# Experts' down projection with stationary weights, and a scatter in quarters of a row

## The chip, the core and the metric

The kernel runs on one core of one Trainium2 chip. The metric is the device time of one execution in microseconds, from start to end. Two executions of the kernel before took 1775.67 us and 1775.62 us, a median of 1775.64 us. The core has five engines that run on their own and wait for each other through semaphores: PE (TensorE, the matrix engine), DVE (VectorE), ACT (ScalarE), POOL (GpSimd) and SP (SyncE, which here only starts transfers). Transfers between HBM and the on-chip memory (SBUF) are run by 16 DMA engines; PE writes its sums to a small second memory, PSUM, of 8 banks.

## The reference

Two encoder layers, each a mixer (Fourier and attention in the first, spatial gating in the second), a layer norm, and a mixture of experts over 512 tokens of 1024 channels. What the change touches is the mixture alone:

```python
def moe_ffn(x, router_w, router_b, w_gate, w_up, w_down, sh_gate, sh_up, sh_down):
    scores = jax.nn.sigmoid((xt @ router_w).astype(jnp.float32))
    ...                       # 8 of 64 experts per token, weights wts
    def expert_block(args):
        toks, rw, e = args
        xb = x_pad[toks]
        hb = jax.nn.silu(xb @ w_gate[e]) * (xb @ w_up[e])
        return (hb @ w_down[e]) * rw[:, None].astype(xb.dtype)
    ...
    routed = jax.ops.segment_sum(yb.reshape(P, D), row_tok, num_segments=T + 1)[:T]
    shared = (jax.nn.silu(xt @ sh_gate) * (xt @ sh_up)) @ sh_down
    return (routed + shared).reshape(B, S, D)
```

All is float32. An expert has a gate and an up matrix of 1024 x 256 and a down matrix of 256 x 1024, 1 MB each, so 3 MB of weights for one expert and 128 experts in the two layers. 512 tokens times 8 choices are 4096 rows in a layer, 64 for an expert on average.

## The kernel before, in words

Each layer's mixture is a stage of 64 expert steps. An expert has room for NB = 96 token slots; what is beyond goes through a path that is not taken unless an expert has more than 96. The 96 slots are 3 blocks (BLOCKS) of 32.

The weights go through a ring of four places of 3 MB. SP starts the loads of gate and up of expert n + 4 when PE has finished gate and up of expert n (semaphore `u_mm_e`), and the load of down when PE has finished down of that place (`down_mm`).

The tokens of an expert are gathered by POOL, four experts ahead, with three indirect DMAs (one for each block): 128 partitions, each one quarter (1 KB) of one of 32 token rows, from `xs` in HBM into `xperm`. The index of each partition comes from a table `idx4_tab`, copied into place by POOL itself (line 1549). DVE turns the gathered rows in 32 x 32 squares (line 1330, `turn_tokens`), so that the channels lie on the partitions.

PE's step for expert n (`expert_step`) is `gate_up(n)` and then `down(n - 1)`. `gate_up` is 64 matmuls, in which 64 columns of the weights are stationary and the 96 slots are the moving operand; two matmuls side by side fill both halves of the array's columns. The trace has two records for a matmul of float32. In `down`, the 96 slots of the hidden values `hT` are stationary and 512 columns of the weights are the moving operand: 4 matmuls. ACT takes the silu, DVE multiplies it with the up product into `hT`.

The result of `down`, 96 rows of 1024 in banks 4 and 5, is weighted and copied to `ysb` by DVE (first half, line 1338) and ACT (second half, line 989), both in `half_out`. POOL then adds it to the sum `acc` in HBM with one indirect DMA of 96 rows of 4 KB, which adds as it writes (line 1575, `scatter`). Since two experts can have the same token, a scatter is issued only when the one before it has landed: POOL waits for `scattered[1 - b]`. The copies to `ysb[b]` wait for the landing of the scatter before that one. Empty slots have an index out of bounds and are left out by the DMA.

POOL's order in the loop is written out by hand: the gather of expert n + 4, then the scatter of expert n. Once in four experts, DVE makes the tables of the next four: `places` (gather indices), `picks` (scatter indices and slot weights); PE gives the sums for them in `slot_table`. After the last expert, PE does the shared expert's down product, POOL waits for the last scatters (`acc_ready`), and ACT loads the sum back.

## Time and profile before

| what | value |
|---|---|
| median of 2 executions | 1775.64 us |
| the profiled execution, time / span of its instructions | 1775.76 us / 1773.8 us |
| TensorE clock granted, mean | 0.986 |
| busy: PE, PEld (weight loads), DVE, ACT, POOL | 96%, 65%, 36%, 14%, 37% |
| HBM read, written | 498.25 MB, 61.60 MB |

Times of the trace are in us from the start of the span. PE and PEld are the matmuls and the loads of stationary operands, which overlap. A DMA's "landing" is the time from its issue to the last increment of its semaphore. The expert stages run from about 267 us to 886 us (layer 0) and from about 1129 us to 1749 us (layer 1). In line numbers, L1575 is the scatter, L1554 the gather, L560 every matmul.

### The profile page before, as it was taken

To read this page: it belongs to the slowest core of one execution; us is meant where nothing else is said; L and a number is where in the kernel's file an instruction comes from. 1 tells how busy PE (TensorE), PEld (TensorE's weight loads), DVE (VectorE), ACT (ScalarE), POOL (GpSimd) and SP (SyncE) were. 2 spreads that over 40 slices of the span, in tenths; PEclk is the share of its full clock that TensorE was granted. 3 is DMA by queue.
4 is the path that set the end of the run, shared out by engine and by line. 5 is a ranking of instruction groups with operands and counts; after the bars stand their busy time and mean duration, and the time that the engine had idled before them with its cause. 6 is when DMAs were issued, how large, how long until landed. Compare 5 with 4: busy or idle time off the path is not lost.

```text
span 1773.8 us, 47940 instructions
## 1 busy us (share of the span) xinstructions
PE 1700.6 (96%) x19932; PEld 1154.6 (65%) x19933; DVE 635.9 (36%) x1294; ACT 243.6 (14%) x457; POOL 654.7 (37%) x794
## 2 busy tenths in 40 slices
PE   6999999999999999999979999999999999999994
PEld 4576467777776777777634456676777777777771
DVE  4645363332322233332264054523333233233226
ACT  0046110101110011011013012011011011011010
POOL 0200025455545555545200000545545555555440
PEclk9999999999999999999989999999999999999997
DMA  7450049999999999999572125599999999999963
GB/s 304 117 173 1 36 187 368 386 391 387 389 392 383 364 387 387 387 392 387 155 256 95 48 107 202 220 393 390 391 386 391 375 389 388 391 387 387 390 228 105
DMA packets 106725, 527.38 MB, mean 297 GB/s; under 512 B 20720, under 2 KB 23416, under 8 KB 56736
## 3 DMA queue, kind: packets, MB, share of 16 engines
q1 hardware_dynamic: 65808, 435.58, 60.4%
q0 software_dynamic: 35488, 76.62, 16.9%
q10 hardware_dynamic: 5360, 14.20, 2.2%
q8 instruction: 52, 0.85, 0.2%
q14 instruction: 17, 0.14, 0.0%
HBM read 498.25 MB, written 61.60 MB: 316 GB/s over the span
## 4 chain that ended last, share of the span: by engine, by line
PE 89%; DMA 5%; DVE 4%; issue 1%; ACTq 0%; POOL 0%; ACT 0%; DVEq 0%; POOLq 0%; SPq 0%
PE ps L560 87%; DMA sum<-work 3%; DMA xperm<-tokens,work 2%; PE ps L836 1%; PE ps L575 1%; DVE xres L1143 1%; DMA lnp<-in_ln_in_b 0%; DVE work L1247 0%; DVE work L1132 0%; DVE xres L1179 0%; DVE xres L1146 0%; DVE work L1338 0%; POOL xperm L1554 0%; PE ps L802 0%; DVE work L1330 0%
## 5 line engine op out<-in xcount | busy, mean ns | idle before, releaser
L560 PEld LDWEIGHTS ps<-work,ring 128*64 128x64 f32 x16384 | 684.0, 139 | 88.1 <-issue 84.2
L560 PE MATMUL ps<-work,ring 128*64 128x96 f32 x16384 | 708.0, 247 | 2.3 <-DVE work L1347 1.2
L560 PE MATMUL ps<-ring,work 128*96 128x512 f32 (+1 forms) x1152 | 525.1, 601 | 0.2 <-issue 0.2
L1554 POOL DMA_INDIRECT xperm<-tokens,work x384 | 395.0, 1029 | 188.6 <-POOL work L1549 106.7
L560 PEld LDWEIGHTS ps<-ring,work 128*96 128x96 f32 (+1 forms) x1152 | 180.7, 166 | 249.9 <-issue 234.5
L1575 POOL DMA_INDIRECT sum<-work x128 | 189.7, 1482 | 415.3 <-DMA sum<-work 254.4
L1347 DVE TENSOR_TENSOR work<-work,ps 128x192 f32<-128x192 f32 x128 | 45.3, 354 | 591.3 <-PE ps L560 435.7
L989 ACT ACTIVATE work<-ps,work 96x512 f32<-96x512 f32 x128 | 87.5, 684 | 767.0 <-PE ps L560 760.2
L1330 DVE STREAM_TRANSPOSE work<-xperm 128x768 f32<-128x768 f32 x128 | 124.7, 975 | 122.1 <-DMA xperm<-tokens,work 121.6
L560 PE MATMUL ps<-ring,xT 128*128 128x512 f32 (+1 forms) x384 | 154.4, 561 | 0.0
L1538 POOL DMA_DIRECT2D tokens<-xperm x8 | 4.4, 552 | 380.8 <-ACT xperm L951 380.8
L560 PE MATMUL ps<-xT,ring 128*128 128x512 f32 (+3 forms) x384 | 142.2, 528 | 0.0
L1338 DVE TENSOR_SCALAR work<-ps,work 96x512 f32<-96x512 f32 x128 | 95.0, 742 | 129.5 <-PE ps L560 129.5
L560 PEld LDWEIGHTS ps<-ring,xT 128*128 128x128 f32 x384 | 73.0, 192 | 75.7 <-issue 74.2
L560 PEld LDWEIGHTS ps<-xT,ring 128*128 128x128 f32 x384 | 71.5, 195 | 64.4 <-issue 59.6
L1549 POOL COPY work<-work 128x3 int32 (+1 forms) x128 | 87.7, 685 | 50.3 <-DVE work L1260 50.2
L560 PE MATMUL ps<-work 128*96 (+5 forms) x928 | 79.4, 255 | 13.4 <-DVE work L1247 10.2
L997 ACT ACTIVATE work<-ps 128x192 f32<-128x192 f32 x128 | 42.4, 331 | 359.0 <-PE ps L560 352.3
L560 PEld LDWEIGHTS ps<-work 128*96 128x96 bf16 (+3 forms) x928 | 62.8, 139 | 39.7 <-issue 34.5
L1247 DVE TENSOR_TENSOR work<-work,consts 128x384 bf16<-128x384 f32 x128 | 66.9, 531 | 0.1
L575 PE MATMUL ps<-consts,xres 128*128 128x128 f32 x128 | 20.4, 311 | 27.8 <-DVE xres L1146 27.8
L575 PEld LDWEIGHTS ps<-consts,xres 128*128 128x128 f32 x128 | 18.8, 197 | 33.5 <-issue 20.8
(132 smaller groups left out, 680.9 us busy)
## 6 DMA issues: line engine op xcount, KB each, us to landing
ring<-in_exp_w_gate SPq DMA_DIRECT2D x128, 1024.0 KB
ring<-in_exp_w_up SPq DMA_DIRECT2D x128, 1024.0 KB
ring<-in_exp_w_down SPq DMA_DIRECT2D x128, 1024.0 KB, 13.2
xperm<-tokens,work POOLq DMA_INDIRECT x384
ring<-in_o_w_in SPq DMA_DIRECT2D x8, 768.0 KB
sum<-work POOLq DMA_DIRECT2D x8, 512.0 KB, 9.7
tokens<-xperm POOLq DMA_DIRECT2D x8, 512.0 KB, 2.9
xperm<-sum ACTq DMA_DIRECT2D x8, 512.0 KB, 6.2
```

The costliest lines, as they stand in the source:

```text
L560: return nc.tensor.matmul(o, lhsT, rhs, start=first, stop=last)
L575: ins = nc.tensor.transpose(ps[:, 4 + (2 * tt + hf) % 4, k * P:(k + 1) * P], xres[:, tt, j::NK], ident)
L836: ins = nc.tensor.transpose(ps[:, 4 + h, c * P:(c + 1) * P], probs[:, m % 2, h, c * P:(c + 1) * P], ident)
L989: nc.scalar.activation(ysb[0:NB, b, 512:1024], ps[0:NB, bank, :], ACT.Copy, scale=w_slot[0:NB, bass.ds(m, 1)]).then_inc(y_act, 1)
L997: nc.scalar.activation(sil[:, b, :], ps[:, 2, 0:FC * NB], ACT.Silu).then_inc(silu_done, 1)
L1247: nc.vector.tensor_tensor(pick[:, b, :, :], bc(rankm[:, :, bass.ds(e, 1)], [P, NT, NB]), bc(iota.unsqueeze(1), [P, NT, NB]), ALU.is_equal) ...
L1330: nc.vector.transpose(xgT[:, b, :, :].rearrange("p j (k s) -> p k j s", s=32), xg[:, u, :, :].rearrange("p k (j f) -> p k j f", f=32)).the ...
L1338: nc.vector.tensor_scalar(ysb[0:NB, b, 0:512], ps[0:NB, bank, :], w_slot[0:NB, bass.ds(m, 1)], None, ALU.mult)\
L1347: nc.vector.tensor_tensor(hT[:, b, :, :], sil[:, b, :].rearrange("p (c s) -> p c s", c=FC), ps[:, 3, 0:FC * NB].rearrange("p (c s) -> p c ...
L1549: pool.tensor_copy(idx4_cur[:, BLOCKS * u:BLOCKS * (u + 1)], idx4_tab[:, bass.ds(n * BLOCKS, BLOCKS)]).then_inc(idx_cp, 1)
L1554: pool.indirect_dma_start(out=xg[:, u, k, :], out_offset=None, in_=xs[l].rearrange("t (a c) -> (t a) c", a=4), in_offset=bass.IndirectOffs ...
L1575: pool.indirect_dma_start(out=acc[l], out_offset=bass.IndirectOffsetOnAxis(ap=idx_cur[0:NB, u:u + 1], axis=0), in_=ysb[0:NB, b, :], in_off ...
```

## The change

The down projection is turned round. Its weights become stationary, 64 columns at a time with every eighth channel, and the 96 slots are the moving operand: 32 matmuls of 64 x 96 for an expert instead of 4 of 96 x 512. The result lies with channels on the partitions, in banks 4 and 5. DVE turns it back in squares of 32, one instruction for each bank (`turn_rows`), into `yrows`, where a partition holds a quarter (256 channels) of one slot in each of the 3 blocks. ACT multiplies by the slot's weight into `ysb`, one instruction for each block, after it has copied the block indices (`rows_out`). POOL scatters with three indirect DMAs, one for each block, of 128 partitions of 1 KB; the indices are those of the gather. All three must have landed before the next expert's scatter is issued.

The copies of indices move from POOL to ACT (`gather_index`, `rows_out`). The table `idx_tab` and the two DVE instructions that made it go. The slot weights are spread over the four quarters by 4 small matmuls for four experts (`spread_weights`), and copied out by DVE (`weights`). `choose` moves ahead of `turn_tokens` on DVE.

```diff
@@ PE, down @@
                     if not first:
                         pe.wait_ge(y_dve, n + base)
-                        pe.wait_ge(y_act, n + base)
-                    for hf in range(2):
+                    for j in range(NK):
                         for c in range(FC):
-                            ins = mm(ps[0:NB, bank + hf, :], hT[:, u % 2, c, :], d[:, c, hf * 512:(hf + 1) * 512],
-                                     c == 0, c == FC - 1)
+                            for half in range(2):
+                                ins = mm(ps[64 * half:64 * half + 64, bank + j // 4, (j % 4) * NB:(j % 4 + 1) * NB],
+                                         d[:, c, 512 * half + j:512 * half + 512:NK], hT[:, u % 2, c, :], c == 0, c == FC - 1)
+                        if j == 3:
+                            ins.then_inc(down_half, 1)
                     ins.then_inc(down_mm, 1)
...
+                def spread_weights(q):
+                    pe.wait_ge(pi_mid, 3 * q + (l * 3 * QUADS + 3))
+                    for k in range(4):
+                        ins = mm(ps[32 * k:32 * k + 32, 7, 408:408 + 4 * BLOCKS], mine32[0:NB, :], pi_spread[0:NB, :], True, True)
+                    ins.then_inc(spread_mm, 1)
@@ ACT @@
-                def half_out(m, b, first, bank=5):
-                    act.wait_ge(down_mm, m + (base + 1))
+                def rows_out(m, b, first):
+                    act.wait_ge(y_dve, m + (base + 1))
                     if not first:
-                        act.wait_ge(scattered[b], (m - b) * 8 + 16 * (l * E // 2))
-                    nc.scalar.activation(ysb[0:NB, b, 512:1024], ps[0:NB, bank, :], ACT.Copy,
-                                         scale=w_slot[0:NB, bass.ds(m, 1)]).then_inc(y_act, 1)
+                        act.wait_ge(scattered[b], (m - b) * 8 * BLOCKS + 16 * BLOCKS * (l * E // 2))
+                    nc.scalar.activation(idx_cur[:, BLOCKS * b:BLOCKS * (b + 1)], idx4_tab[:, bass.ds(m * BLOCKS, BLOCKS)], ACT.Copy)
+                    for k in range(BLOCKS):
+                        ins = nc.scalar.activation(ysb[:, b, k, :], yrows[:, b, k, :], ACT.Copy,
+                                                   scale=w_slot[:, bass.ds(m * BLOCKS + k, 1)])
+                    ins.then_inc(y_act, 1)
+
+                def gather_index(n, u):
+                    nc.scalar.activation(idx4_cur[:, BLOCKS * u:BLOCKS * (u + 1)], idx4_tab[:, bass.ds(n * BLOCKS, BLOCKS)], ACT.Copy)\
+                        .then_inc(idx_cp, 1)
...
                     nc.scalar.activation(sil[:, b, :], ps[:, 2, 0:FC * NB], ACT.Silu).then_inc(silu_done, 1)
+                    if more is not None:
+                        if u == 0:
+                            act.wait_ge(idx4_done, more + (l * QUADS + 1))
+                        gather_index(n + SLOTS, u)
                     if not (first and u == 0):
-                        half_out(n - 1, 1 - b, first and u < 3)
+                        rows_out(n - 1, 1 - b, first and u < 3)
@@ DVE @@
-                def half_out(m, b, first, bank=4):
-                    dve.wait_ge(down_mm, m + (base + 1))
+                def turn_rows(m, b, first, bank=4):
                     if not first:
-                        dve.wait_ge(scattered[b], (m - b) * 8 + 16 * (l * E // 2))
-                    nc.vector.tensor_scalar(ysb[0:NB, b, 0:512], ps[0:NB, bank, :], w_slot[0:NB, bass.ds(m, 1)], None, ALU.mult)\
-                        .then_inc(y_dve, 1)
+                        dve.wait_ge(y_act, m + (base - 1))
+                    for half, ready in ((0, down_half), (1, down_mm)):
+                        dve.wait_ge(ready, m + (base + 1))
+                        ins = nc.vector.transpose(yrows[:, b, :, :].rearrange("p k (f j) -> p k j f", j=NK)[:, :, 4 * half:4 * half + 4, :],
+                                                  ps[:, bank + half, 0:4 * NB].rearrange("p (j k s) -> p k j s", k=BLOCKS, s=32))
+                    ins.then_inc(y_dve, 1)
@@ POOL @@
                     if not first:
                         pool.wait_ge(xgT_done, n + (base - 3))
-                    if u == 0:
-                        pool.wait_ge(idx4_done, q + (l * QUADS + 1))
-                    pool.tensor_copy(idx4_cur[:, BLOCKS * u:BLOCKS * (u + 1)], idx4_tab[:, bass.ds(n * BLOCKS, BLOCKS)]).then_inc(idx_cp, 1)
                     pool.wait_ge(idx_cp, n + (base + 1))
...
                 def scatter(n, u, q, first):
                     b = u % 2
-                    if u == 0:
-                        pool.wait_ge(idx_done, q + (l * QUADS + 1))
-                    if not (first and u < 2):
-                        pool.wait_ge(scattered[b], (n - b) * 8 + 16 * (l * E // 2))
-                    pool.tensor_copy(idx_cur[0:NB, u:u + 1], idx_tab[0:NB, bass.ds(n, 1)]).then_inc(row_cp, 1)
-                    pool.wait_ge(row_cp, n + (base + 1))
-                    pool.wait_ge(y_dve, n + (base + 1))
                     pool.wait_ge(y_act, n + (base + 1))
                     if not (first and u == 0):
-                        pool.wait_ge(scattered[1 - b], (n - u) * 8 + (16 * ((u + 1) // 2) + 16 * (l * E // 2)))
+                        pool.wait_ge(scattered[1 - b], (n - u) * 8 * BLOCKS + 16 * BLOCKS * ((u + 1) // 2 + l * E // 2))
                     pool.sem_inc(pool_tick, 1)
-                    pool.indirect_dma_start(
-                        out=acc[l], out_offset=bass.IndirectOffsetOnAxis(ap=idx_cur[0:NB, u:u + 1], axis=0),
-                        in_=ysb[0:NB, b, :], in_offset=None, bounds_check=T - 1, oob_is_err=False,
-                        compute_op=ALU.add).then_inc(scattered[b], 16)
+                    for k in range(BLOCKS):
+                        pool.indirect_dma_start(
+                            out=acc[l].rearrange("t (a c) -> (t a) c", a=4),
+                            out_offset=bass.IndirectOffsetOnAxis(ap=idx_cur[:, BLOCKS * b + k:BLOCKS * b + k + 1], axis=0),
+                            in_=ysb[:, b, k, :], in_offset=None, bounds_check=4 * T - 1, oob_is_err=False,
+                            compute_op=ALU.add).then_inc(scattered[b], 16)
```

POOL's order ahead of and in the first turn of the loop (`xperm<-tokens,work` is a gather, `sum<-work` a scatter, COPY a copy of indices), before:

```order
L1549 COPY work<-work 128x3
L1554 DMA xperm<-tokens,work 128x256 x3
L1568 COPY work<-work 96x1
L1575 DMA sum<-work 608x1024
L1549 COPY work<-work 128x3
L1554 DMA xperm<-tokens,work 128x256 x3
L1568 COPY work<-work 96x1
L1575 DMA sum<-work 608x1024
```

and now:

```order
L1597 DMA xperm<-tokens,work 128x256 x3
L1612 DMA sum<-work 2432x256 x3
L1597 DMA xperm<-tokens,work 128x256 x3
L1612 DMA sum<-work 2432x256 x3
L1597 DMA xperm<-tokens,work 128x256 x3
```

The two copies for each expert have left POOL, and each scatter is three DMAs where it was one, between the same gathers.

ACT's order for the two steps ahead of its loop (128x192 is the silu, 96x512 the half of the result), before:

```order
L997 ACTIVATE work<-ps 128x192 [waits h_done,g_mm]
L989 ACTIVATE work<-ps,work 96x512 [waits down_mm]
L997 ACTIVATE work<-ps 128x192 [waits h_done,g_mm]
L989 ACTIVATE work<-ps,work 96x512 [waits scattered0,down_mm]
L1007 DMA xT<-in_sh_w_down 128x2048
```

and now:

```order
L1028 ACTIVATE work<-ps 128x192 [waits h_done,g_mm]
L1020 ACTIVATE work<-work 128x3
L1012 ACTIVATE work<-work 128x3 [waits y_dve]
L1014 ACTIVATE work<-xT,work 128x256 x3
L1028 ACTIVATE work<-ps 128x192 [waits h_done,g_mm]
L1020 ACTIVATE work<-work 128x3
L1012 ACTIVATE work<-work 128x3 [waits scattered0,y_dve]
L1014 ACTIVATE work<-xT,work 128x256 x3
L1042 DMA xT<-in_sh_w_down 128x2048
```

ACT has the index copies and the whole weighting, and its wait is now for DVE's turn (`y_dve`) instead of for PE.

## Rows read from the trace of the kernel before

**Rows 1.** The page's part 1 and 4: busy time, chain that ended last by engine.
```profile
PE 1700.6 (96%) x19932; PEld 1154.6 (65%) x19933; DVE 635.9 (36%) x1294; ACT 243.6 (14%) x457; POOL 654.7 (37%) x794
...
PE 89%; DMA 5%; DVE 4%; issue 1%; ACTq 0%; POOL 0%; ACT 0%; DVEq 0%; POOLq 0%; SPq 0%
```
**Rows 2.** Timeline of one expert step in layer 0: start, us, engine, operation, [idle before].
```profile
703.48 3.67 PE L560 MATMUL ps<-ring,work 128*96 128x512 f32 x8
...
707.08 5.51 PE L560 MATMUL ps<-work,ring 128*64 128x96 f32 x128
...
712.52 3.67 PE L560 MATMUL ps<-ring,work 128*96 128x512 f32 x8
```
**Rows 3.** Busy time in two stretches, one per layer; last the clock, DMA share, GB/s.
```profile
700.00:750.00 50.00, 50.00 (x787) 37.18 (x782) 14.04 (x28) 5.41 (x11) 27.07 (x33) 1.00 1.02 390
1450.00:1500.00 50.00, 50.00 (x759) 36.28 (x759) 14.87 (x29) 5.76 (x11) 26.67 (x33) 1.00 1.02 387
```
**Rows 4.** DMA view of 1440 to 1500 us: packets, MB, share; an issue's us to landing.
```profile
q1 hardware_dynamic: 2719, 19.83, 79.9%
...
ring<-in_exp_w_down SPq DMA_DIRECT2D x7, 1024.0 KB, 12.7
```
**Rows 5.** The same view of 1620 to 1680 us.
```profile
q1 hardware_dynamic: 2749, 20.02, 81.1%
...
ring<-in_exp_w_down SPq DMA_DIRECT2D x6, 1024.0 KB, 18.9
```
**Rows 6.** Waits of SP's queue: line, waited for, us in total, times, longest.
```profile
SPq L499 <- PE ps L560: 862.6, 124, 105.8
```
**Rows 7.** View of line 1575, the scatter: durations, idle time before it, landing.
```profile
L1575 POOL DMA_INDIRECT sum<-work x128: 1430/1485/1516, 285.1 to 1737.0; - x128
...
  DMA sum<-work: 254.4, 81
...
DMA to landing us min/median/max: 4.2/8.4/9.9
```
**Rows 8.** Chain that ended last, start of layer 1: start, us, what.
```profile
1146.23 8.90 DMA sum<-work
...
1156.14 8.05 DMA sum<-work
...
1165.18 10.09 DMA sum<-work
```
**Rows 9.** View of line 1554, the gather: durations.
```profile
L1554 POOL DMA_INDIRECT xperm<-tokens,work x384: 994/1004/1384, 255.9 to 1709.5; - x192
```
**Rows 10.** Timeline of POOL after rows 8: three gathers of one expert.
```profile
1158.69 1.06 POOL L1554 DMA_INDIRECT xperm<-tokens,work  x1 [0.85 <-POOL work L1549]
1160.05 1.01 POOL L1554 DMA_INDIRECT xperm<-tokens,work  x1 [0.30 <-issue]
1161.36 1.00 POOL L1554 DMA_INDIRECT xperm<-tokens,work  x1 [0.30 <-issue]
```
**Rows 11.** Chain, the third gather of an expert to its landing, at two places.
```profile
525.11 6.49 DMA xperm<-tokens,work
...
1191.80 8.09 DMA xperm<-tokens,work
```
**Rows 12.** Chain at layer 0's end, where no weights are loaded any more.
```profile
875.56 4.46 DMA sum<-work
...
880.99 5.05 DMA sum<-work
```
**Rows 13.** Groups by form: DVE's turn and copy, ACT's copy, PE's strided weight load.
```profile
L1330 DVE STREAM_TRANSPOSE work<-xperm 128x768 f32<-128x768 f32 x128 | 124.7, 975 | 122.1 <-DMA xperm<-tokens,work 121.6
L1338 DVE TENSOR_SCALAR work<-ps,work 96x512 f32<-96x512 f32 x128 | 95.0, 742 | 129.5 <-PE ps L560 129.5
L989 ACT ACTIVATE work<-ps,work 96x512 f32<-96x512 f32 x128 | 87.5, 684 | 767.0 <-PE ps L560 760.2 <-DMA sum<-work 6.8
...
L575 PEld LDWEIGHTS ps<-consts,xres 128*128 128x128 f32 x128 | 18.8, 197 | 33.5 <-issue 20.8 <-DVE xres L1146 12.1
```

More of the change, by code:

```diff
@@ L167, in build @@
         pick = pe_w.bitcast(BF16).rearrange("p (b t s) -> p b t s", b=4, t=NT)
[L168 to L176 removed]
+        pi = pi_w[:, 0:12].rearrange("p (e c) -> p e c", e=4)
+        pi_part, pi_wt = pi_w[:, 24:28], pi_w[:, 28:32]
+        pi_spread = pi_w[:, 32:44]
+        cnt_tab = ix_w[:, 0:E].bitcast(I32)
+        w_slot = ix_w[:, E:E + BLOCKS * E]
+        idx_f = ix_w[:, 4 * E:5 * E]
+        cnt_max = ix_w[:, 5 * E:5 * E + 1].bitcast(I32)
+        idx_cur = ix_w[:, 5 * E + 4:5 * E + 4 + 4 * BLOCKS].bitcast(I32)
+        of_idx = ix_w[:, 5 * E + 20:5 * E + 21].bitcast(I32)
+        of_f, of_w1, of_w2, of_wt = (ix_w[:, 5 * E + 21 + i:5 * E + 22 + i] for i in range(4))
         idx4_tab = ix4_w[:, 0:BLOCKS * E].bitcast(I32)
@@ L190, in build @@
         of_sil = sil_w[:, 0:FC * NB].rearrange("p (c s) -> p c s", c=FC)
-        ysb = y_w.rearrange("p (b d) -> p b d", b=2)
+        ysb = y_w[:, 0:2 * BLOCKS * 256].rearrange("p (b k c) -> p b k c", b=2, c=256)
+        of_y = y_w[:, 0:D]
+        yrows = xT_w[:, 2048:2048 + 2 * BLOCKS * 256].rearrange("p (b k c) -> p b k c", b=2, c=256)
         sh_sil = sh_w[:, 0:FC * T].rearrange("p (c t) -> p c t", c=FC)
@@ L269, in build @@
         g_mm, u_mm_e, silu_done, h_done = (sem(n) for n in ("g_mm", "u_mm_e", "silu_done", "h_done"))
-        down_mm, y_dve, y_act = sem("down_mm"), sem("y_dve"), sem("y_act")
+        down_half, down_mm, y_dve, y_act = sem("down_half"), sem("down_mm"), sem("y_dve"), sem("y_act")
+        spread_mm = sem("spread_mm")
         counts_read = sem("counts_read")
@@ L669, in moe @@
                 pick_table(0)
-                shared_in(u, 1, 6).then_inc(shg_mm, 1)
+                shared_in(u, 1, 6, 0, 2 * P)
+                spread_weights(0)
+                shared_in(u, 1, 6, 2 * P, T).then_inc(shg_mm, 1)
                 base = l * E
@@ L726, in moe @@
                     expert_step(n, n % SLOTS, n == 0, n == 1)
+                    if n % SLOTS == 1:
+                        spread_weights(n // SLOTS + 1)
                 with pe.Fori(2, QUADS - 1) as q:
@@ L730, in moe @@
                         expert_step(q * SLOTS + u, u)
+                        if u == 1:
+                            spread_weights(q + 1)
                 for u in range(SLOTS):
@@ L997, in expert_step, with quad @@
                     nc.scalar.activation(sil[:, b, :], ps[:, 2, 0:FC * NB], ACT.Silu).then_inc(silu_done, 1)
+                    if more is not None:
+                        if u == 0:
+                            act.wait_ge(idx4_done, more + (l * QUADS + 1))
+                        gather_index(n + SLOTS, u)
                     if not (first and u == 0):
-                        half_out(n - 1, 1 - b, first and u < 3)
-                def quad(q, first):
+                        rows_out(n - 1, 1 - b, first and u < 3)
+                def quad(q, first, last=False):
                     act.wait_ge(idx_done, q + (l * QUADS + 1))
                     for u in range(SLOTS):
-                        expert_step(q * SLOTS + u, u, first)
+                        expert_step(q * SLOTS + u, u, first, None if last else q + 1)
                 quad(0, True)
@@ L1009, in moe @@
                     quad(q, False)
-                quad(QUADS - 1, False)
-                half_out(E - 1, 1, False, 1)
+                quad(QUADS - 1, False, True)
+                rows_out(E - 1, 1, False)
                 overflow_act(act, l)
@@ L1314, in moe @@
                 shared_mul(0)
+                weights(0)
                 for b in range(4):
@@ L1352, in expert_step @@
                     if not (first and u == 0):
-                        half_out(n - 1, 1 - b, first and u < 3)
+                        turn_rows(n - 1, 1 - b, first and u < 3)
                 def quad(q, first=False, last=0):
@@ L1361, in between, with chosen @@
                                 slot_table(q + 1)
+                            if u == 2 and last < 2:
+                                weights(q + 1)
+                        def chosen():
                             if last < 1:
                                 choose(q * 4 + (8 + u), u, False, q + 2)
-                        expert_step(q * SLOTS + u, u, last < 2 or u < SLOTS - 2, first, between)
+                        expert_step(q * SLOTS + u, u, last < 2 or u < SLOTS - 2, first, chosen, between)
                 turn_tokens(0, 0, 0)
```

62 lines of the change are left out of this document (31 added, 31 removed).

## The prediction

> **What bounds the kernel now.** I read the page's busy shares and chain first. PE is busy 96% of the span and has 89% of the chain [rows 1], which looks like a kernel that any saving on PE shortens. A busy PE is not yet a PE that nothing else keeps pace with, so I looked at one expert step in the timeline and then at the two things that run beside it, the DMA engines and POOL's scatters.
>
> The timeline gives PE's own pace. From the start of one down product to the start of the next are 712.52 - 703.48 = 9.04 us, 3.60 us of them (703.48 to 707.08) down, the rest 5.44 us gate and up [rows 2]. The granted clock there is 1.00, the higher level of 2.4 GHz, and PE has no gap [rows 3].
>
> The same stretches show the DMA engines at a share of 1.02 and 387 to 390 GB/s [rows 3]: their packets fill all of the time. How fast do weights arrive then? In 60 us of layer 1 the weights' queue moves 19.83 MB [rows 4] and 20.02 MB [rows 5]; an expert has three loads of 1024 KB, 3.15 MB, so that is 6.3 to 6.4 experts, one in **9.5 us**. PE takes one in 9.04. PE is thus slightly faster than its supply, and lives on the lead that the four ring places give at the start of a layer; the landing time of a down load grows from 12.7 to 18.9 us between the two stretches [rows 4, 5], which is the lead being used up. SP does wait for PE to free places, 862.6 us in all [rows 6]; that says only that the loads are asked for late enough to queue up, not that the engines have time left.
>
> POOL's scatters are the third chain. A scatter may start only when the one before has landed; it lands 8.4 us after its issue in the median, and 81 of 128 scatters found POOL waiting for that landing [rows 7]. At the start of layer 1 these landings are the chain that ended last: 1146.23 + 8.90 = 1155.13, and the next scatter starts at 1156.14, 1.0 us later [rows 8]. So the scatters' own pace is 8.4 + 1.0 = **9.4 us**. What was measured from the first scatter of a layer to its 64th: (880.99 - 285.1) / 63 = 9.46 us in layer 0 [rows 7, 12], (1737.0 - 1146.23) / 63 = 9.38 us in layer 1 [rows 7, 8]. Three chains, PE 9.04, scatter 9.4, weights 9.5, lie within half a microsecond of each other, and PE is the shortest.
>
> **The change part by part.** *PE's down product.* 32 matmuls of 64 x 96 take the place of 4; gate and up are 64 of just this form in 5.44 us [rows 2], so down takes 2.72 instead of 3.60 us: 0.88 us less for each expert, 113 us over 128 if PE alone set the pace. The weights are now read with a step of 8 elements; the kernel's transposes of `xres` load with that step already, 197 ns for 128 columns [rows 13], so I add nothing; PE would have 0.4 us and more of cover to the next chain anyway. The four `spread_weights` matmuls for four experts lie under the same cover; PE's wait for DVE there comes two steps after DVE began the table.
>
> *DVE and ACT.* DVE loses a copy of 0.74 us and gains two turns of 384 elements, half of the gather's turn of 0.975 us [rows 13]: 1.0 us, or 1.4 if reading PSUM costs as in the copy that goes. ACT loses 0.68 us and gains three copies of 256, between half of 0.684 and all of it [rows 13], and two tiny ones: 1.5 to 2.5 us. In 50 us the two were busy 14 to 15 and 5 to 6 us [rows 3], so per step of 9 us both stay far below it. The result is ready some 1.5 us later than before. Behind ACT's new wait for `y_dve` stands the silu of the next expert but one, which is due only when gate is done, 2.7 us after down ends. Cover of all this: the wait for the landing of the last scatter. If that cover were gone, it would be a later start of each scatter and not a slower pace.
>
> *POOL's copies.* They and their waits lie between the scatter's issue and its landing, where POOL sits idle 254 us in all for the landing [rows 7]. Taking them away gains nothing.
>
> *The scatter.* This is the term that decides. The next scatter now waits for three landings, and POOL issues the three one after the other. Issuing a DMA of 128 rows of 1 KB takes 1.00 us, with 0.30 us between two, as for the gathers [rows 9, 10]. The scatter's 1.485 us is for 96 rows of 4 KB that add [rows 7], 15.5 ns a row against the gather's 7.8; I take the gather's, whose row size and row count are the new ones, and keep 15.5 x 128 = 1.98 us as the other end. The third DMA is so issued 2 x 1.3 = 2.6 us after the first (4.6 at the other end). Its landing under load: the third gather of an expert lands 6.49 to 8.09 us after its issue [rows 11], the old scatter after 8.4 us [rows 7]. A piece of the scatter has the shape of the gather and the adding of the scatter; I take 7.0 us, ends 6.4 and 8.9. The pace of the scatters is then 1.0 + 2.6 + 7.0 = 10.6 us.
>
> That exceeds the weights' 9.5, so the DMA engines get some air: they are then full for 90% of the time. A lone scatter without weights beside it landed after 4.46 us [rows 12] instead of 8.4; a tenth of the difference of 3.9 is 0.4, and with the load of the shorter cycle 0.3 remain: **10.3 us**.
>
> How this reaches PE: ACT may refill `ysb` only when the scatter two before has landed, and its silu stands behind that; within three experts PE waits for it. POOL's gathers of the next tokens move 2.6 us back behind the scatters, but they are four experts ahead. POOL is busy 6 x 1.3 + 1.0 = 8.8 of the 10.3 us, not the bound yet.
>
> *Bytes and packets.* The bytes are the same; there are six more completion steps an expert. I charge the DMA engines 0.05 us, which the longer cycle covers; without that cover it is the 9.55 of the first rival.
>
> **The sum**, against the profiled execution (span 1773.8, time 1775.8; the median of the runs is 1775.6). A layer has 60 intervals under load and 3 at the end, where the ring is empty: 1.0 + 2.6 + 4.5 = 8.1 us. 60 x 10.3 + 3 x 8.1 = 642 us, against 595.9 and 590.8 before: 46 + 51 us. The last scatter lands 2.6 + 4.5 = 7.1 us after its start instead of 5.05 [rows 12], 2 us more in each layer. Together 46 + 51 + 4 = 101 us, so 1775.8 + 101, about **1877 us**.
>
> **The rivals.** *The pieces overlap (same).* If a third piece lands no later than the one large scatter did, 8.4 us after the first issue, the weights are the bound: 60 x 9.55 + 3 x 8.1 = 597, which is 1 + 6 us, with the tails some 10 us: 1786 us. PE's spare 0.9 us could catch up the stalls that the chain shows, so this case runs from 1755 to 1800. For it: small pieces are done sooner on each engine. Against: the third gather alone needs 6.4 us and more from its issue. The Trainium skill, page "DMA: Bandwidth & Descriptors", section "Anatomy of one DMA — SWDGE (gpsimd) path", fits a DMA at about 2.0 us plus its bytes over 436 GB/s; by that, an estimate, a piece of 128 KB lands in 2.3 us, the train in 4.9, and this rival would hold. The row of 8.4 us under load speaks against that rule here. The same page, section "Rules for kernel authors", advises to put many small transfers into one large one, which speaks against the change.
>
> *Adding costs by the row (much slower).* With 1.98 us an issue the third piece starts 4.6 us after the first, and lands perhaps 8.0 after that: 13.6 us, with a third of the load gone about 12.7. 60 x 12.7 + 3 x 11 = 795, or 199 + 204 + 10 us more: 2190 us. For it: 15.5 against 7.8 ns a row. Against: if the old row of 4 KB counted as two units, 192 units of 7.7 ns fit it as well, and a new row would be one.
>
> *The other side: PE's gain comes through.* If the DMA engines can give an expert in less than 8.2 us, and the pieces land as early as in the first rival or earlier, PE sets the pace at 8.16 us and the time is 1776 - 113 = 1663 us; half of it, for a supply at 8.6, is 1720. It decides at a supply under 9.04 us an expert. For it: SP waits for PE. Against: the share of 1.02, and the landing time that grows while SP waits.
>
> **How the numbers follow.** My forecast, a pace of 9.8 to 11.5 us (1815 to 2020 us), gets 0.62; the costly rows 0.16; the overlap 0.17; PE's gain 0.05. What this kernel's measurement can tell from no change is taken as 2%, 1740 to 1811 us. So faster 0.05, same 0.17, slower 0.78. The range of 1780 to 2090 us leaves out PE's gain, half of the overlap case, and the upper part of the costly rows.
>
> **What would show it.** Right: the scatter line shows three times as many issues of about 1.0 us; POOL's idle time before them is for landings; first scatter to 64th takes about 640 us; matmuls have gaps before gate and up, with DVE or ACT as releaser; the DMA share falls to about 0.9. The PE step is right if down takes 2.7 us without gaps. Wrong: landings of the third piece under 5.5 us at a DMA share of 1.0 (overlap), an issue near 2 us (costly rows), or weights above 400 GB/s with PE still without gaps (PE's gain).

## The result: 273 us slower, and the profile after

The changed kernel took 2048.99 us, the median of two runs (2046.28 and 2051.70). Against 1775.64 us that is a ratio of 1.154, with a 95% interval of 1.150 to 1.158: 273 us more, where 101 were forecast. The direction was right and the time lies in the range given, but the loss is 2.7 times as large as the sum said; the range reached that far only because it took in part of the rival with the costly rows. The profiled run is the one of 2051.7 us. Where two runs of one kernel lie more than 1.5% apart, as in experiment 5, the longer one is left aside.

From the page of the changed kernel, whose span is 2049.7 us: busy time of each engine, what the DMA engines moved, and the queue of POOL's transfers (packets, MB, share of 16 engines).

```profile
PE 1796.3 (88%) x27388; PEld 1547.8 (76%) x27389; DVE 743.4 (36%) x1422; ACT 340.4 (17%) x963; POOL 1020.0 (50%) x794
...
DMA packets 147701, 527.75 MB, mean 257 GB/s; under 512 B 37104, under 2 KB 72568, under 8 KB 97696
...
q0 software_dynamic: 76448, 76.73, 18.7%
```

PE fell from 96 to 88% of a longer span. The bytes are the same (527.38 MB before), but POOL's queue has 76,448 packets; on the page of before it has 35,488, of 76.62 MB.

The scatter's line in the changed kernel: shortest, median and longest issue in ns, first and last start, then POOL's idle time before it.

```profile
L1612 POOL DMA_INDIRECT sum<-work x384: 1541/1561/1751, 286.5 to 2016.4; - x192
...
  DMA sum<-work: 188.0, 61
  issue: 170.5, 307
```

An issue takes 1.56 us, not the 1.00 us of [rows 9] that the sum took. POOL's timeline shows what that makes of one interval, from a scatter's first piece to the next scatter's (start, us, engine, operation, idle before it and what ended it):

```profile
706.22 1.61 POOL L1612 DMA_INDIRECT sum<-work  x1 [2.80 <-DMA sum<-work]
708.14 1.57 POOL L1612 DMA_INDIRECT sum<-work  x1 [0.30 <-issue]
710.02 1.55 POOL L1612 DMA_INDIRECT sum<-work  x1 [0.30 <-issue]
711.87 1.07 POOL L1597 DMA_INDIRECT xperm<-tokens,work  x1 [0.30 <-issue]
...
716.97 1.61 POOL L1612 DMA_INDIRECT sum<-work  x1 [1.38 <-DMA sum<-work]
```

The train of three takes 710.02 - 706.22 = 3.80 us, and from the last piece's issue to the next scatter pass 6.95 us, landing and hand-over together: 10.75 us. This is one of the shorter intervals. In layer 1 the first scatter starts at 1286.33 and the 64th at 2012.73:

```profile
1286.33 1.62 POOL L1612 DMA_INDIRECT sum<-work  x1 [4.73 <-ACT work L1014]
...
2012.73 1.54 POOL L1612 DMA_INDIRECT sum<-work  x1 [2.40 <-issue]
```

That is 726.4 / 63 = **11.53 us** an expert, against 9.38 before: 2.15 us more, and 126 such intervals make 271 of the 273 us. Other intervals are longer than that. On average 11.53 - 3.80 = 7.73 us pass from the last piece's issue to the next scatter. The waits of the changed kernel name it (engine, line, what was waited for, us in total, times, longest):

```profile
ACT work L1012 <- DVE xT L1379: 922.2, 125, 14.7
DVE work L1370 <- DMA xperm<-tokens,work: 655.4, 119, 12.5
...
POOL sum L1612 <- DMA sum<-work: 188.0, 61, 7.1
...
PE ps L566 <- DVE xT L1379: 172.2, 57, 8.6
```

DVE's wait for gathered tokens, 121.6 us before [rows 13], is 655.4 us. The turn of the rows (L1379) stands behind it on DVE, ACT waits for that turn, and so does PE, whose banks it empties. One place in the timeline, all engines:

```profile
621.94 1.15 POOL L1597 DMA_INDIRECT xperm<-tokens,work  x1 [0.30 <-issue]
...
629.91 0.98 DVE L1370 STREAM_TRANSPOSE work<-xperm 128x768 f32<-128x768 f32 x1 [7.69 <-DMA xperm<-tokens,work]
...
630.87 1.53 DVE L1379 STREAM_TRANSPOSE xT<-ps 128x384 f32<-128x384 f32 x2
...
632.55 4.92 PE L566 MATMUL ps<-work,ring 128*64 128x96 f32 x64 [2.08 <-DVE xT L1379]
```

The third gather is issued at 621.94, right after the scatter before it, and DVE gets its tokens at 629.91. Only then does it turn the rows, and PE, idle for 2.08 us, goes on.

The stretches of 50 us that [rows 3] shows before, now (busy time and count of PE, PEld, DVE, ACT, POOL; clock, DMA share, GB/s):

```profile
700.00:750.00 50.00, 42.36 (x854) 40.97 (x848) 12.49 (x22) 6.86 (x23) 30.00 (x24) 0.99 0.96 340
1450.00:1500.00 50.00, 39.08 (x716) 37.56 (x714) 15.80 (x30) 7.06 (x24) 29.83 (x24) 0.86 0.86 283
```

PE has gaps, and the granted clock is 0.99 and 0.86, the latter a mix of the levels of 1.2 and 2.4 GHz; before, without gaps, it was 1.00.

### The profile page after: what moved, and what is told of

It is laid out like the page before. It is cut to its first block and busy times, and to the rows that moved or that the text cites. A ratio compares the mean times of both kernels' runs of the same rounds, so it can differ in the third digit from the quotient of the medians.

```text
span 2049.7 us, 63622 instructions
## 1 busy us (share of the span) xinstructions
PE 1796.3 (88%) x27388; PEld 1547.8 (76%) x27389; DVE 743.4 (36%) x1422; ACT 340.4 (17%) x963; POOL 1020.0 (50%) x794
## 3 DMA queue, kind: packets, MB, share of 16 engines
q0 software_dynamic: 76448, 76.73, 18.7%
## 5 line engine op out<-in xcount | busy, mean ns | idle before, releaser
L566 PE MATMUL ps<-work,ring 128*64 128x96 f32 x24576 | 1232.1, 264 | 174.4 <-DVE xT L1379 172.2
L566 PEld LDWEIGHTS ps<-work,ring 128*64 128x64 f32 x24576 | 1211.3, 166 | 194.9 <-issue 189.8
L1612 POOL DMA_INDIRECT sum<-work x384 | 604.4, 1574 | 395.6 <-DMA sum<-work 188.0
L1370 DVE STREAM_TRANSPOSE work<-xperm 128x768 f32<-128x768 f32 x128 | 125.0, 977 | 655.6 <-DMA xperm<-tokens,work 655.4
L1379 DVE STREAM_TRANSPOSE xT<-ps 128x384 f32<-128x384 f32 x256 | 203.0, 864 | 18.9 <-PE ps L566 18.5
L1012 ACT ACTIVATE work<-work 128x3 int32 (+1 forms) x128 | 26.3, 205 | 940.6 <-DVE xT L1379 922.2
L1014 ACT ACTIVATE work<-xT,work 128x256 f32<-128x256 f32 x384 | 167.1, 498 | 0.0
L566 PE MATMUL ps<-work 128*96 (+5 forms) x928 | 98.1, 259 | 4.7 <-DVE work L1351 3.0
L566 PEld LDWEIGHTS ps<-work 128*96 128x96 bf16 (+3 forms) x928 | 74.0, 138 | 21.1 <-issue 6.9
L1020 ACT ACTIVATE work<-work 128x3 int32 (+1 forms) x120 | 23.5, 196 | 303.8 <-DVE work L1295 303.8
L566 PE MATMUL ps<-ring,work 128*128 128x512 f32 x128 | 55.4, 592 | 0.0
L566 PEld LDWEIGHTS ps<-ring,work 128*128 128x128 f32 x128 | 24.1, 190 | 29.2 <-issue 28.4
```

Of the source, the lines that this page charges most:

```text
L566: return nc.tensor.matmul(o, lhsT, rhs, start=first, stop=last)
L1012: nc.scalar.activation(idx_cur[:, BLOCKS * b:BLOCKS * (b + 1)], idx4_tab[:, bass.ds(m * BLOCKS, BLOCKS)], ACT.Copy)
L1014: ins = nc.scalar.activation(ysb[:, b, k, :], yrows[:, b, k, :], ACT.Copy, scale=w_slot[:, bass.ds(m * BLOCKS + k, 1)])
L1020: nc.scalar.activation(idx4_cur[:, BLOCKS * u:BLOCKS * (u + 1)], idx4_tab[:, bass.ds(n * BLOCKS, BLOCKS)], ACT.Copy)\
L1370: nc.vector.transpose(xgT[:, b, :, :].rearrange("p j (k s) -> p k j s", s=32), xg[:, u, :, :].rearrange("p k (j f) -> p k j f", f=32)).the ...
L1379: ins = nc.vector.transpose(yrows[:, b, :, :].rearrange("p k (f j) -> p k j f", j=NK)[:, :, 4 * half:4 * half + 4, :], ps[:, bank + half, ...
```

## The experiments

Ratios are to the kernel before, run on the same chip beside them.

**1. Take the wait for the scatter before away.** Two sums in HBM, one for even and one for odd experts, so that a scatter waits for none that is under way; a second sum is zeroed, loaded and added.

```diff
-                    if not (first and u == 0):
-                        pool.wait_ge(scattered[1 - b], ...)
...
-                            out=acc[l].rearrange("t (a c) -> (t a) c", a=4),
+                            out=accs[l][b].rearrange("t (a c) -> (t a) c", a=4),
```

> The changed kernel with two sums in HBM, one for even and one for odd experts, added up when they are read back; so a scatter waits for the landing of the scatter two before and not for the last one. The second sum costs some 10 us (its zeros, its read, 8 additions of 1.2 us). Theory 1 (the chain of landings sets the pace: 0.9 from landing to issue + 3.8 until the third issue + 6.4 landing = 11.1 us, mean 11.6): the pace falls to the next limit, POOL's issues of 9.7 us or the DMA engines' 10.0 us of packets per expert, so 1850 to 1890 us. Theory 2 (DVE's wait for gathered tokens stands ahead of its turn of the rows, and the gather is issued behind the scatter: 655 us of waiting): no change beyond 2%, 2010 to 2065 us. Theory 3 (the packets of 1 KB fill the DMA engines): 1900 to 1960 us.

Measured: 1893.44 us, ratio 1.067 [1.060, 1.074], just above the range of theory 1. 156 us go with the wait. POOL's idle time before the scatters is no longer for a landing (188.0 us in the changed kernel):

```profile
L1615 POOL DMA_INDIRECT sum<-work x384: 1542/1562/1925, 287.2 to 1856.1; - x192
...
  issue: 126.3, 341
  ACT work L1016: 97.2, 42
```

The chain of landings was the largest part of the loss, but not all of it.

**2. Turn the rows ahead of the tokens on DVE.** If the wait for tokens holds the rows back, the order of the two on DVE should matter.

```diff
+                    if not (first and u == 0):
+                        turn_rows(n - 1, 1 - b, first and u < 3)
                     if turn:
                         turn_tokens(n + 2, (u + 2) % SLOTS, b)
                     between()
-                    if not (first and u == 0):
-                        turn_rows(n - 1, 1 - b, first and u < 3)
```

> The changed kernel with DVE's two turns of the down rows ahead of its turn of the gathered tokens, nothing else. Theory 1 (chain of landings): DVE's waits move but the pace stays, 2010 to 2060 us. Theory 2 (loop over the gather: scatter issue, gather issue, gather landing, token turn, row turn, two experts in 20 us): the pace falls towards 10 us, 1860 to 1930 us. Theory 3: 2010 to 2060 us.

Measured: 2113.88 us, ratio 1.191 [1.179, 1.203], 65 us slower than the change and outside all three expectations. With the order of experiment 2 and the sums of experiment 1:

> Both edits together. Theory 1: as two sums alone, 1850 to 1890 us. If theories 1 and 2 both hold and each covers the other: well below either alone, 1850 to 1880 against 1950 or more each. Theory 3 alone: 1900 to 1960 us.

Measured: 1867.51 us, ratio 1.052 [1.049, 1.055], 26 us less than two sums alone. The order on DVE thus matters once the chain is gone. With the chain it did harm: DVE's wait for tokens, 655.4 us in the changed kernel, is 738.7 us in its profile. ACT, which waited 922.2 us for turned rows, there waits 689.1 us for the landing of the scatter two before and 129.0 us for turned rows. Why the order alone makes it slower than the change was not settled; experiment 8 goes at the wait from its other end.

**3. Pieces that write instead of adding.** The same three DMAs of 128 x 1 KB with `compute_op` left out; the rows are then not summed.

> The changed kernel with scatters that write instead of adding, so the sum of the experts is left out (each row holds one expert's share). Waits, rows and bytes written are the same. Theory 1: if the issue of 1.57 us is the price of adding, it falls to 1.0 us and the pace to 0.9 + 2.6 + 5.5 to 6.4 = 9.0 to 9.9 us, 1790 to 1840 us. If the issue stays near 1.57 us, the price lies in scattering and not in adding, and the time stays above 1950 us. Theory 3: rows of 1 KB go out in packets of 4 KB again as in the gather, 1790 to 1850 us.

Measured: 1839.93 us in one run. Its page and its scatter line:

```profile
DMA packets 110846, 527.84 MB, mean 287 GB/s; under 512 B 20824, under 2 KB 24536, under 8 KB 60832
...
q0 software_dynamic: 39584, 76.67, 11.5%
```
```profile
L1612 POOL DMA_INDIRECT sum<-work x384: 966/993/1396, 286.1 to 1805.4; - x192
```

Without adding, an issue takes the 1.0 us of a gather, and the packets under 2 KB are 24,536 instead of 72,568. So it is the adding, not the shape, that costs 0.57 us an issue and keeps each 1 KB apart. What I had not expected stands in the windows of this run:

```profile
500.00:550.00 50.00, 49.85 (x990) 48.21 (x990) 17.79 (x32) 8.95 (x29) 31.26 (x31) 1.00 0.93 370
```

PE has next to no gaps, at a granted clock of 1.00, and yet the kernel is 64 us slower than before. The gain on PE did not exist. Experiments 5 to 7 follow that up.

**4. The kernel before with its scatter in quarters.** The old down product, and four DMAs of 96 rows of 1 KB for one of 96 rows of 4 KB.

```diff
+                    for k in range(4):
+                        pool.indirect_dma_start(
+                            out=acc[l].rearrange("t (a c) -> (t a) c", a=4), ...
+                            in_=ysb[0:NB, b, 256 * k:256 * k + 256], ...
+                            compute_op=ALU.add).then_inc(scattered[b], 16)
```

> The kernel before with its own down product and copies, its scatter alone cut: four DMAs of 96 rows of 1 KB that add in place of one of 96 rows of 4 KB. Chain of landings: 0.9 us hand-over, three spacings of 96 x 12.2 ns + 0.3 = 1.5 us, last piece 6.4 us after its issue, 11.8 us an expert instead of 9.4, so 126 x 2.4 = 300 us more: 2000 to 2150 us, without any of the change's PE, DVE or ACT work. If the new down product or the rows' way through DVE and ACT is at fault, it stays at 1776 to 1810 us.

Measured: 2267.22 us, ratio 1.275 [1.266, 1.284], more than expected. The scatter's group in its profile (busy us, mean ns of one, idle time before it):

```profile
L1579 POOL DMA_INDIRECT sum<-work,xperm x512 | 738.6, 1443 | 356.3 <-issue 121.7 <-ACT work L990 99.7 <-DMA sum<-work,xperm 63.7
```

The quartered scatter alone makes the kernel far slower; no part of the new down product is needed for it. An issue of 96 adding rows of 1 KB takes 1.44 us, where 96 rows of 4 KB took 1.485 [rows 7] and 128 rows of 1 KB take 1.56. My 12.2 ns a row in the expectation, like the two slopes in the prediction, was wrong: neither bytes nor rows make most of the price. The kernel is 218 us slower than the changed one, 1.7 us an expert. Its fourth issue comes about 3 x (1.44 + 0.30) = 5.2 us after its first, an estimate from the line above, against 3.80 us in the change; that is most of it.

**5. A third of the scatter.** Only the first of the three pieces is issued.

```diff
-                    for k in range(BLOCKS):
+                    for k in range(1):
```

> The changed kernel with the first of the three pieces of each scatter alone; two thirds of the rows are left out of the sum. The chain is then 0.9 + 7 or less, about 8 us. If the weights' supply of 9.5 us then bounds, as the prediction had it, 1760 to 1790 us. If PE does (its matmuls of gate, up and down took 1194 us busy without the chain in the run with plain writes, 9.33 us an expert, and the router's share of about 0.5 comes on top), no faster than that run: 1815 to 1850 us.

Measured: 1822.91 us (a second run took 1860.79). It is not the weights' 1760 to 1790: with a light scatter the changed kernel is still slower than before.

**6. Down weights side by side.** As 5, with 64 neighbouring columns as stationary operand instead of every eighth.

```diff
-                                         d[:, c, 512 * half + j:512 * half + 512:NK], hT[:, u % 2, c, :], ...
+                                         d[:, c, 512 * half + 64 * j:512 * half + 64 * (j + 1)], hT[:, u % 2, c, :], ...
```

> As the run with one piece, and the down weights are read 64 columns side by side instead of with a step of 8, so that the sum's columns stand in another order. Weight loads average 166 ns with the step-8 ones among them and 139 ns for gate and up alone, so the step-8 loads are worth (3 x 166 - 2 x 139) = 220 ns. If the step is what makes down slow, 64 x 81 ns = up to 5 us less of load time, of which matmuls hide a part: down falls from about 3.8 to 2.75 us, PE's pace to 8.8, and the time to 1700 to 1780 us, by how fast weights arrive. If the step costs nothing, as the prediction had it, the time is that of the run with one piece.

Measured: 1735.29 us, ratio 0.976 [0.968, 0.984], 88 us less than experiment 5. PE's groups for gate, up and down together, first in experiment 3 (step 8), then here (busy us, mean ns):

```profile
L566 PE MATMUL ps<-work,ring 128*64 128x96 f32 x24576 | 1194.3, 260 | 7.9 <-DVE xT L1379 3.1 <-issue 2.6 <-DVE work L1389 1.2
L566 PEld LDWEIGHTS ps<-work,ring 128*64 128x64 f32 x24576 | 1182.8, 166 | 20.6 <-issue 19.4 <-DVE work L1370 0.3
```
```profile
L566 PE MATMUL ps<-work,ring 128*64 128x96 f32 x24576 | 1056.6, 249 | 37.6 <-DVE xT L1379 18.2 <-issue 16.9 <-DVE work L1389 1.2
L566 PEld LDWEIGHTS ps<-work,ring 128*64 128x64 f32 x24576 | 1037.2, 140 | 56.7 <-issue 55.7
```

Before, gate and up alone took 708.0 us and down 469.7:

```profile
L560 PE MATMUL ps<-work,ring 128*64 128x96 f32 x16384 | 708.0, 247 | 2.3 <-DVE work L1347 1.2 <-DVE work L1330 1.0
L560 PE MATMUL ps<-ring,work 128*96 128x512 f32 x1024 | 469.7, 602 | 0.2 <-issue 0.2
```

By 128 experts, down took 3.67 us before; with step 8 it takes (1194.3 - 708.0) / 128 = 3.80 us; side by side (1056.6 - 708.0) / 128 = 2.72 us. The weight loads say the same in the trace of experiment 3, 1 us out of a down product (step 8) and 2 us out of gate and up (step 2); the second number behind the bar is the mean of one in ns:

```profile
L566 PEld LDWEIGHTS ps<-work,ring 128*64 128x64 f32 x19 | 1.3, 220 | 0.0
```
```profile
L566 PEld LDWEIGHTS ps<-work,ring 128*64 128x64 f32 x52 | 2.2, 138 | 0.0
```

The change made PE's down product slower, and the step did that: without it the product is faster than before.

The same weights under the full scatter, that is, the changed kernel with this one edit:

> The changed kernel, its down weights read 64 columns side by side instead of with a step of 8 (the sum's columns stand in another order), its scatters as they are. If the chain of scatter landings at 11.5 us an expert sets the pace, a down product that is 0.85 us shorter changes nothing: 2030 to 2065 us. If PE's slower down product has a part in the 273 us, 126 x 0.85 = 107 us go: about 1940 us.

Measured: 2061.96 us, ratio 1.159 [1.152, 1.166]: nothing gained. And on top of two sums and rows turned first:

> Two sums, rows turned first, and the down weights side by side (the sum's columns stand in another order). If PE bounds the kernel with two sums, 1867 - 107 = 1760 us. If POOL's issues do (three adding pieces 3.8 + 1.85, three gathers 2.7 + 1.3 = 9.65 us an expert), the pace of 9.9 to 10.0 falls to 9.65 at best: 1825 to 1867 us.

Measured: 1851.96 us, ratio 1.041 [1.038, 1.044]: 16 us, not 107. PE is not what holds either of these two any longer.

**7. What bounds the kernel before?** Its weights' supply is lightened by a sixth (first the kernel before, then the kernel of experiment 6):

```diff
-                    load_gate_up(l, n, slot_of(IT_EXP[l] + u))
+                    load_gate_up(l, n, slot_of(IT_EXP[l] + u), NK // 2)
```

> The kernel before, its loads of the up weights cut to their first half from the fifth expert of a layer on (the matmuls read what is in the place). One sixth of the weights' bytes goes. If the supply of 9.5 us bounds the kernel before, as the prediction had it, PE's 9.04 takes over: about 1775 - 126 x 0.45 = 1720 us. If PE bounds it (9.04 and the router's work of every fourth expert), 1765 to 1778 us.

Measured: 1758.20 us, ratio 0.9885 [0.981, 0.996]. Between the two expectations, but nearer to PE's:

```profile
700.00:750.00 50.00, 50.00 (x788) 37.24 (x784) 14.04 (x28) 5.39 (x11) 26.37 (x32) 1.00 0.99 333
```

PE has no gaps, as before, and 333 GB/s are moved instead of 390. The DMA share is 0.99 all the same.

> One piece of the scatter, down weights side by side, and the up weights' loads cut to their first half from the fifth expert of a layer on. If the weights' supply is what kept that kernel at 1735 us, the time falls to PE's own pace, 1690 us or less. If PE is at its pace already, 1720 to 1738 us.

Measured: 1726.34 us, 9 us less than experiment 6, and the intervals of their ratios overlap ([0.967, 0.974] here): the supply costs that kernel little, if anything. And the chain of the kernel before, taken away as in experiment 1:

> The kernel before with two sums, so that a scatter no longer waits for the one before. If the scatter chain of 9.4 us holds it back in part, 1750 to 1765 us. If PE bounds it (9.04 and the router's work of every fourth expert), no gain, and the second sum's zeros, loads and additions come on top: 1775 to 1795 us.

Measured: 1768.33 us, ratio 0.994 [0.992, 0.996], 0.6% faster than before, outside both expectations by a little. **This is the fastest kernel here that computes the whole sum**, and it beats both. From the first scatter of a layer to its 64th it takes 581.7 and 583.3 us, 9.23 and 9.26 us an expert, where the kernel before took 595.9 and 590.8. The chain thus cost the kernel before 22 us in its expert stages, 1.2%, of which the second sum and the rest of the kernel take a part back. PE's busy time shows where part of the 22 us went, first in the kernel before, then here (columns as in the stretches of 50 us):

```profile
300.00:850.00 550.00, 542.89 (x8112) 395.62 (x8112) 165.50 (x336) 58.87 (x116) 284.52 (x344) 0.99 1.02 385
```
```profile
300.00:850.00 550.00, 550.00 (x8300) 400.68 (x8299) 166.09 (x342) 60.02 (x118) 286.92 (x348) 1.00 1.02 388
```

Before, PE had gaps, 7.1 us in these 550, and a granted clock of 0.99; without the chain it has neither. The lighter loads do much the same: 585.5 and 582.4 us from first to 64th scatter. So the two gains look like largely the same one; both edits together were not run.

**8. The gather ahead of the scatter.** POOL's order alone: the gather of expert n + 5 is issued before the scatter of expert n.

```diff
-                        gather(i * SLOTS + (SLOTS + u), u, False, i + 1)
+                        gather(i * SLOTS + (SLOTS + 1 + u), (u + 1) % SLOTS, False, i + 1)
                         scatter(i * SLOTS + u, u, i, False)
```

> The changed kernel, POOL's order alone altered: the gather of expert n + 5 is issued before the scatter of expert n, no longer behind it. The mean pace is 11.5 us an expert, the chain of landings by its parts 0.9 + 3.8 + 6.4 = 11.1. If the rest is the gather that stands behind the scatter's train, with VectorE waiting for its tokens ahead of the turn of the rows, the pace falls to 11.1 and the time to 1985 to 2010 us. If the long intervals have another cause, it stays at 2035 to 2065 us, or grows as with the rows turned first (2114).

Measured: 1988.21 us, ratio 1.117 [1.108, 1.127]. 61 us go, to where the chain by its parts should set the pace. DVE's wait for tokens is down from 655.4 us:

```profile
ACT work L1012 <- DMA sum<-work: 1008.2, 122, 14.2
...
DVE work L1370 <- DMA xperm<-tokens,work: 213.2, 89, 5.2
```

ACT, which waited for turned rows, now waits for the landing of the scatter two before. With two sums as well:

> Two sums, and the gather a place ahead of the scatter. With the chain of landings gone, the gathers' place costs what it cost between two sums (1893 us) and two sums with the rows turned first (1868 us): if it is the wait for tokens, 1850 to 1870 us, POOL's own issues of 9.65 us an expert setting the pace; if it is VectorE's order alone, about 1893 us.

Measured: 1847.07 us, ratio 1.038 [1.034, 1.042], 3 us below the expected range. POOL then issues without a pause in stretches like this one:

```profile
696.77 1.62 POOL L1615 DMA_INDIRECT sum<-work  x1 [0.30 <-issue]
...
702.42 1.07 POOL L1602 DMA_INDIRECT xperm<-tokens,work  x1 [0.30 <-issue]
...
706.45 1.62 POOL L1615 DMA_INDIRECT sum<-work  x1 [0.30 <-issue]
```

Six issues, three of each kind, take 706.45 - 696.77 = 9.68 us. That is POOL's own floor, already above the 9.38 of before, and no shorter PE step gets below it, as the kernel of 1851.96 us shows. PE is full as well: it is busy 547.59 of 550 us, and four experts take it this long (start, us, what):

```profile
300.00:850.00 550.00, 547.59 (x10977) 534.54 (x10976) 212.92 (x386) 101.09 (x330) 433.86 (x330) 1.00 1.04 370
```
```profile
602.72 18.58 PE L568 MATMUL ps<-work,ring 128*64 128x96 f32 x384
621.23 1.81 PE L568 MATMUL ps<-work 128*96 x16
...
623.65 18.58 PE L568 MATMUL ps<-work,ring 128*64 128x96 f32 x384
642.16 0.25 PE L568 MATMUL ps<-work,consts 96*32 96x12 f32 x8
642.34 0.31 PE L568 MATMUL ps<-work,ring 128*64 128x96 f32 x2
```

That is (642.34 - 602.72) / 4 = 9.90 us an expert, against 9.38 before (worked out below). Two steps of gate, up and down take 18.51 us, 9.26 each; the matmuls for the tables take 2.42 us from start to start instead of 1.35, and why was not settled; `spread_weights` adds 0.18.

So the 273 us come apart like this: 61 with the gather's place (2049 to 1988), 141 with the chain of landings (1988 to 1847), and 71 that remain, with PE and POOL both at a pace above 9.38. From first to 64th scatter the two layers take 619.5 and 620.4 us there, 53 us of the 71 more than before; the rest, the second sum's cost among it, was not taken apart. The parts depend on the order in which they are taken: two sums first took 156.

## Why the prediction was right in direction and wrong in size

- **What bounds the kernel before: wrong.** "PE is the shortest" of three chains, at 9.04 us, left out the router's work on PE. Two neighbouring down products in the trace of before, where it comes:

```profile
721.56 3.67 PE L560 MATMUL ps<-ring,work 128*96 128x512 f32 x8
725.07 0.84 PE L560 MATMUL ps<-work 128*96 x16
725.77 0.81 PE L560 MATMUL ps<-work,tok_all 128*128 128x384 bf16 x4
726.51 5.50 PE L560 MATMUL ps<-work,ring 128*64 128x96 f32 x128
731.95 1.53 PE L560 MATMUL ps<-ring,work 128*96 128x512 f32 x3
```

  Here the step takes 731.95 - 721.56 = 10.39 us, 1.35 more, once in four experts. That makes (4 x 9.04 + 1.35) / 4 = 9.38 us an expert. The measured 9.38 and 9.46 [rows 7, 8] can't be set beside it as they stand: they hold the last steps of a layer, which need no new tables, and a 64th scatter that follows the 63rd without gate and up between them. In the same count the kernel without the chain, whose PE has no gaps, takes 9.23 and 9.26 us (experiment 7). So of the measured 9.46 and 9.38 all but 0.1 to 0.2 us are PE's own pace: PE set most of it. The rest goes with the chain, and so do the gaps in which PE waited for DVE's tables, 10.2 us in all. The weights came at PE's pace because their loads are asked for as PE frees places [rows 6]; experiment 7 puts the supply and the scatter at about 1% each, by the look of it largely the same 1%. The DMA share of 1.02 was no proof: it is 0.99 at 333 GB/s too.
- **PE's down product, -0.88 us: wrong.** It takes 0.13 us more by busy time; by starts, as the forecast counted, a step takes 9.26 us instead of 9.04, 0.22 more. The count of matmuls and their price were right, as 2.72 us in experiment 6 shows; the step of 8, costed at nothing from [rows 13], costs 1.08 us. A load of 64 columns takes 138 ns in gate and up (step 2) and 220 ns in down (step 8). The row chosen as a witness, 128 columns in 197 ns, had no load of 64 columns with another step beside it. The Trainium skill, page "SBUF — State Buffer", section "Door 1: The DMA port swizzle (why `[64,N]` ≈ `[32,N]`)", says that reads within one line of 16 bytes go at full speed, that each read which crosses to a new line pays, and that a step of 4 in float32 is still free; by that, step 2 is free and step 8 is not. The 138 and 220 ns agree.
- **The scatter's issue, 1.00 us: the term that failed most.** 1.56 us was measured, so the train is 3.80 instead of 2.6 us, 1.2 us an expert or 151 us over 126 intervals, of the 172 us that the forecast lacks. Both ends of the working were drawn by the row (7.8 and 15.5 ns); experiments 3 and 4 show that adding itself costs about 0.57 us an issue. The forecast's gather had the shape but not the adding.
- **Hand-over and landing, 1.0 + 7.0 us: close on average, in part by luck.** 7.73 us on average, 6.95 at the place shown. The average holds intervals in which the next scatter waited for its rows, and they for tokens, and not for the landing alone; the forecast had no such wait. With train, landing and relief as measured the interval is 11.53 instead of 10.3 us, 155 of the 172 us.
- **Relief of 0.3 us by a lighter load: not seen.** The measured pace lies above the sum without it (10.6).
- **The gathers "are four experts ahead": wrong.** They are four ahead in number, but the gather that DVE waits for is issued directly in front of or behind a scatter, and so shares its wait. Moving it 2.6 us back (3.8 in truth) was costed at nothing; issuing it one scatter earlier gave 61 us back (experiment 8).
- **Bytes and packets, 0.05 us: wrong in kind, without weight here.** No row gave the 0.05. POOL's queue doubled its packets, since adding rows of 1 KB go apart. DMA share and speed stayed below those of before while the chain set the pace, and the last kernel of experiment 8 scatters in the same pieces at 1847 us, so they are not what held the changed kernel.
- **DVE undersized, ACT as taken.** A turn from PSUM takes 864 ns, not 0.5 to 0.7 us, and ACT's three copies 498 ns each, within 0.34 to 0.68. What the longer turns cost was not tried:

```profile
L1379 DVE STREAM_TRANSPOSE xT<-ps 128x384 f32<-128x384 f32 x256 | 203.0, 864 | 18.9 <-PE ps L566 18.5
...
L1014 ACT ACTIVATE work<-xT,work 128x256 f32<-128x256 f32 x384 | 167.1, 498 | 0.0
```

- **The rivals.** The overlap (1786 us) fell, since the train was longer, not shorter. Of "adding costs by the row" the price of 4.6 us for two spacings was too high (3.80), but its direction, an adding DMA that is dearer to issue, was the truth that the likeliest case lacked. PE's gain could not come, but not for the reason given: PE's own step grew. The measured pace of 11.53 us lies just above the forecast's own span of 9.8 to 11.5.

## What to carry to other kernels

A transfer that is cut into pieces pays its issue once for each piece, and a chain through the landing pays it in series: take the price from a row of the same kind of DMA (here adding), not of the same shape, and sum all issues of the queue to find its floor. Before an engine is called "not the bound", add the work that comes only every few steps; if its pace then comes near the measured one and it has no gaps, it is the bound, whatever share the DMA engines show. And an operand read with a new step is a new operation, to be bounded from both sides like any other.

## What the runs showed of the hardware beyond that

- An indirect DMA that adds costs POOL about half as much again to issue as one that writes: 1.56 against 0.99 us for 128 rows of 1 KB; 96 rows that add take 1.44 us at 1 KB and 1.485 at 4 KB [rows 7].
- Rows of 1 KB that add leave 76,448 packets in POOL's queue for the same bytes, rows that write 39,584.
- Loading 64 float32 columns as weights takes 138 ns with a step of 2, and 220 ns with a step of 8.
- The busy share of the DMA engines was 1.02 at 390 GB/s in the kernel before and 0.99 at 333 GB/s with its lightened loads: it did not tell whether more could be moved.
